# Value tiles of one branch ahead of the convolution, layer 0 modulation beside attention, rope tables in the opening

## The edit

The four mvalue tiles become tiles 10 to 13 and the conv tiles 14 to 21, in both layers. The top-k rounds take the widest block of rows first, start at tile 14 and reach into the ogate tiles. The 24 modulation columns of layer 0 and their transfers move from tiles 22 to 29 into the attention steps 2 to 19; their two buffers now lie where the mLSTM values were. In the opening the first 16 columns come in eight groups of two, the first two weight tiles are loaded ahead of them, the constants come in parts, and the angles and both reduced tables are formed between the groups, ahead of h; the two Sin activations stay at tile 2.

```diff
 MIX1_TILES = ([("latent", c, c) for c in range(2)] + [("rows", 0, 7), ("ikey", 0, 6), ("key", 0, 2), ("iquery", 0, 29)]
-              + [("key", c, 2 + c) for c in range(1, 4)] + [("query", 0, 28)] + [("conv", c, 8 + c) for c in range(8)]
-              + [("mvalue", c, 24 + c) for c in range(4)] + [("value", c, 20 + c) for c in range(4)]
+              + [("key", c, 2 + c) for c in range(1, 4)] + [("query", 0, 28)]
+              + [("mvalue", c, 24 + c) for c in range(4)] + [("conv", c, 8 + c) for c in range(8)] + [("value", c, 20 + c) for c in range(4)]
...
-        iitems = [(tb, h) for tb in range(1, NT) for h in range(HEADS)]
-        IDX0 = CONV0 + 1
+        ranked = [3, 2, 1]
+        iitems = [(tb, h) for tb in ranked for h in range(HEADS)]
+        IDX0 = MV0 + 1
...
-        rounds_at = {13: 1, 14: 4, 15: 4, 16: 4, 17: 4, 18: 4, 19: 5, 20: 5, 21: 4, 22: 4, 23: 4, 24: 4, 25: 1}
+        rounds_at = {14: 3, 15: 2, 16: 2, 17: 2, 18: 2, 19: 2, 20: 2, 21: 3, 22: 3, 23: 5, 24: 5, 25: 5,
+                     26: 3, 27: 3, 28: 3, 29: 3}
...
-        MOD0 = V0
-        mods = [range(0)] * IN1
-        for t in range(MOD0, IN1):
-            w_ = IN1 - MOD0
-            mods[t] = range((t - MOD0) * MODS // w_, (t + 1 - MOD0) * MODS // w_)
+        MOD0 = 2
+        mods_at = {p: range((p - MOD0) * MODS // (STEPS + 1 - MOD0), (p + 1 - MOD0) * MODS // (STEPS + 1 - MOD0))
+                   for p in range(MOD0, STEPS + 1)}
...
+            for n in range(MODS):
+                if n == 0:
+                    sp.wait_ge(mout, MH)
+                if n >= 2:
+                    sp.wait_ge(mod_used, n - 1)
+                sp.dma_start(mod_raw[n % 2][:], a["wmod"][48 * rest_of + MOD_FIRST + n]).then_inc(mod_in[n % 2], 16)
...
             for n, (h, sb) in enumerate(mitems):
...
                 if sb == 0 and n:
                     mweight(n - 1)
-                    for c in mods[OG0 + h - 1]:
-                        modulate(c)
+                    rank(OG0 + h - 1)
...
             for p in range(STEPS + 1):
...
+                for n in mods_at.get(p, ()):
+                    modulate(n)
+            if MODS:
+                dve.wait_ge(mod_used, MODS)
+                ...
             dve.wait_ge(summed, NT)
...
     def prelude(sems, jun):
         def sync(sp):
+            sp.dma_start(posi1[:], a["pos1"].partition_broadcast(P)).then_inc(pos_in, 16)
+            sp.dma_start(m.cst[:, C_FREQ:C_COLS], a["cst"][:, C_FREQ:C_COLS]).then_inc(pos_in, 16)
             sp.dma_start(cbc[:], a["c"].partition_broadcast(P)).then_inc(c_in, 16)
-            for j in range(4):
-                for c in range(cols_per * j, cols_per * (j + 1)):
+            s.loads(sp, 0, 2)
+            for j in range(MOD_FIRST // 2):
+                for c in (2 * j, 2 * j + 1):
                     sp.dma_start(first_mods[:, c, :], a["wmod"][c]).then_inc(cols_in[j], 16)
                 if j == 1:
                     sp.dma_start(m.x[:], a["x"]).then_inc(x_in, 16)
...
         def vector(dve):
-            dve.wait_ge(cst_in, 16)
-            dve.tensor_reduce(side, rot, AX_X, ALU.add).then_inc(side_set, 1)
+            dve.wait_ge(pos_in, 32)
+            rope_angles(dve, table, posi1, ang1)
...
+            tables(0.0, m.sin)
             dve.wait_ge(c_act, 1)
-            for j in range(4):
-                if j == 3:
+            for j in range(MOD_FIRST // 2):
+                if j == 2:
+                    tables(0.25, m.cos)
+                if j == 6:
                     jun.invert(dve, step)
-                dve.wait_ge(cols_in[j], 16 * cols_per)
+                dve.wait_ge(cols_in[j], 32)
```

More of the change, by code:

```diff
@@ L655, in build @@
     og = mx("og", [P, MH, T])
+    vm_at = mx.at
     vm = mx("vm", [P, NT, MH, MD + 1])
+    cc = Arena(nc, mx.at, D * 4)("cc", [P, D])
     wi, ir, fr = mx("wi", [8, T]), mx("ir", [MH, T]), mx("fr", [MH, T])
@@ L681, in build @@
     cbc = Arena(nc, mix0 + 68 * 1024, D * 4)("cbc", [P, D])
-    rmod = Arena(nc, rawb_at, D * 4)("rmod", [P, D])
-    mod_raw = (rmod, mod_raw2[0])
+    mod_raw = [Arena(nc, vm_at + 4 * D * i, 4 * D)(f"mod_raw1{i}", [P, D]) for i in range(2)]
     ang1 = Arena(nc, sel_at, T * 4)("ang1", [P, T])
@@ L693, in build @@
         "latent_sq", "latent_sum", "latent_root", "latent_ready", "sine_ready", "swapped_in0", "swapped_in1", "swapped_in2", "rope_done",
-        "conv_base", "conv_done", "ones_set", "reduced", "rope_order", "order", "act_order",
+        "conv_base", "conv_done", "ones_set", "order", "act_order",
         "c_in", "c_act", "mod_in0", "mod_in1", "mod_used",
@@ L700, in build, with first_mixer @@
         "summed", "root_in", "root", "ascaled", "aturned", "ahead", "late_ready")
-    def first_mixer(sems, t0, h_ready, pa, rest_of=None, angles_in=None):
+    def first_mixer(sems, t0, h_ready, pa, rest_of=None, reduced=None):
         bank_free = sems[0:8]
         (latent_sq, latent_sum, latent_root, latent_ready, sine_ready, swapped_in0, swapped_in1, swapped_in2, rope_done,
-         conv_base, conv_done, ones_set, reduced, rope_order, order, act_order,
+         conv_base, conv_done, ones_set, order, act_order,
          c_in, c_act, mod_in0, mod_in1, mod_used,
@@ L762, in sync @@
                     swap_halves(sp, turns_[r % 3], sines[r % 3], swapped_in[r % 3])
[L763 to L773, removed]
+                if MODS and t == V0 - 4:
+                    sp.wait_ge(gate_sums, 1)
+                    sp.wait_ge(wi_turned, 1)
+                    sp.dma_start(cc[:], a["c"].partition_broadcast(P)).then_inc(c_in, 16)
+            for n in range(MODS):
[4 more added lines that the diff above has]
+                sp.dma_start(mod_raw[n % 2][:], a["wmod"][48 * rest_of + MOD_FIRST + n]).then_inc(mod_in[n % 2], 16)
         def gpsimd(pool):
@@ L816, in index, with token_values @@
                           start=True, stop=True).then_inc(iscore, 1)
+            def token_values(t):
+                kind, c = kinds[t]
+                b0 = 0 if kind == "mvalue" else 4
+                if kind == "mvalue" and c == 0:
+                    claim(0, 1, 2, 3)
+                if kind == "value" and c == 0:
+                    pe.wait_ge(irelu, len(iitems))
+                    pe.wait_ge(cols_ready, 1)
+                for kk in range(2):
+                    s.ready(pe, t0 + t, kk)
+                    k = 2 * c + kk
+                    wc = slice(kk * T, (kk + 1) * T)
+                    for tb in range(NT):
+                        tc = slice(tb * P, (tb + 1) * P)
+                        o = ps[b0 + tb][:]
+                        pe.matmul(o, m.hh[:, k, tc], m.wh[:, t % 2, wc], start=(k == 0), stop=False)
+                        pe.matmul(o, m.hh[:, k, tc], m.wl[:, t % 2, wc], start=False, stop=False)
+                        last = pe.matmul(o, m.hl[:, k, tc], m.wh[:, t % 2, wc], start=False, stop=(k == KD - 1))
+                    last.then_inc(s.slot_done[kk], 1)
+                    if kk == 0 and t in index_at:
+                        index(index_at[t][0])
+                        index(index_at[t][1])
+                if t in index_at:
+                    index(index_at[t][2])
             claim(0, 1)
@@ L829, in tensor @@
             pe.matmul(ps[4][:], ones, m.sq[:, 1, :], start=False, stop=True).then_inc(latent_sum, 1)
-            for t in range(3, MV0):
+            for t in range(3, OG0):
                 kind, c = kinds[t]
+                if kind in ("mvalue", "value"):
+                    token_values(t)
+                    continue
                 if kind in ("query", "iquery"):
@@ L855, in tensor @@
                     index(index_at[t][2])
-                if t == 9:
-                    claim(0)
+                if t == 4:
+                    claim(2)
                     for tb in range(NT):
-                        ins = pe.transpose(ps[0][:, 8 * tb:8 * tb + 8], wi[0:8, tb * P:(tb + 1) * P],
+                        ins = pe.transpose(ps[2][:, 8 * tb:8 * tb + 8], wi[0:8, tb * P:(tb + 1) * P],
                                            ident[0:8, 0:8])
                     ins.then_inc(wi_turned, 1)
[L863 to L887, removed]
+                if t == V0 - 2:
                     pe.wait_ge(irelu, len(iitems))
@@ L1029, in scalar @@
                     act.sem_inc(latent_sq, 1)
-                if t == 2 and angles_in is not None:
+                if t == 2 and reduced is not None:
                     act.wait_ge(reduced, 2)
@@ L1049, in scalar @@
                                    scale=pa[:, A_CW + 24 + c:A_CW + 25 + c]).then_inc(conv_base, 1)
+                    if c == 1:
+                        act.wait_ge(gate_sums, 1)
+                        act.activation(f_row[:], f_row[:], ACT.Exp, scale=-1.0).then_inc(m_exp, 1)
                     if c:
                         silu(c - 1)
-                if kind == "mvalue" and c == 0:
+                    if MODS and c == 6:
+                        act.wait_ge(c_in, 16)
```

(108 more changed lines are left out.)

## The computation

```python
def first_block(x, c, ...):
    c_act = silu(c)
    for l in range(2):
        mod = c_act @ w_mod[l] + b_mod[l]                 # 6144 values: 48 columns of 128
        sh_m, sc_m, g_m, sh_f, sc_f, g_f = split(mod, 6)
        h = rms_norm(x, mix_norm_pre[l]) * (1 + sc_m) + sh_m
        x = x + g_m * rms_norm(hybrid_mixer(h, ...), mix_norm_post[l])
        ...                                               # swiglu with sh_f, sc_f, g_f

def hybrid_mixer(h, ...):
    (cq, k_att, v_att, k_idx, w_idx, q_m, k_m, v_m, o_m, i_m, f_m) = split(h @ w_in)
    cq = rms_norm(cq)                                     # "latent"
    q, q_idx = rope(cq @ w_q_up), rope(cq @ w_qidx_up)    # "query", "iquery"
    k, k_idx = rope(k_att), rope(k_idx)                   # "key", "ikey"
    att = dsa_attention(q, k, v_att, q_idx, k_idx, w_idx) # index scores, top 128 keys, softmax
    qk = silu(causal_dwconv(concat([q_m, k_m])))          # "conv", 4 taps
    hm = mlstm(qk, v_m, i_m, f_m)                         # v_m: "mvalue"; v_att: "value"
    hm = sigmoid(o_m) * rms_norm(hm)                      # "ogate"
    return concat([rms_norm(att), hm]) @ w_out
```

## Where the time went without the edit

| What | Before |
|---|---|
| median of the runs | 3364.57 us |
| profiled execution: its own time / its span | 3365.19 us / 3363.3 us |
| PE, DVE, ACT, POOL busy | 93%, 47%, 38%, 39% |
| granted TensorE clock, mean | 0.962 |
| first product of layer 0's mixer starts (PE) | 48.30 us |
| layer 0: first product of the mixer to first of the late output products | 48.30 to 386.73 us (338.4) |
| layer 1: the same two | 844.00 to 1144.15 us (300.2) |
| layer 1: idle time of PE ahead of the first mvalue product | 6.4 us |
| layer 1: idle time of PE at the scores of the first ogate tile | none shown |

### Its profile

One profiled execution on the slowest core, in us unless ns is written; L12 is line 12 of the kernel. 1 busy time (PEld: TensorE's weight loads), 2 busy tenths in 40 slices (PEclk: granted clock), 3 DMA queues, 4 the chain that ended last, 5 costly groups with the idle time before them and its releaser, 6 DMA issues. The chain is left out here.

```text
span 3363.3 us, 39411 instructions
## 1 busy us (share of the span) xinstructions
PE 3132.9 (93%) x14764; PEld 2468.3 (73%) x14764; DVE 1576.9 (47%) x2533; ACT 1273.5 (38%) x2494; POOL 1306.3 (39%) x1118
## 2 busy tenths in 40 slices
PE   4986989998999989999999998999989999989998
PEld 3665768886766768886877785888868777768886
DVE  6786456621686344211343644554043445355521
ACT  3333532223434432233354433444234534334432
POOL 2332235543332224443442442444434334424443
PEclk9997989999999889999999998999999999989999
DMA  5324126632311113222321121223223211212321
GB/s 205 116 101 150 38 96 243 243 118 83 116 63 51 38 60 101 94 93 83 109 96 39 51 71 61 94 95 100 92 83 101 76 45 51 89 62 95 100 93 71
DMA packets 92397, 316.50 MB, mean 94 GB/s; under 512 B 11952, under 2 KB 12208, under 8 KB 92080
## 3 DMA queue, kind: packets, MB, share of 16 engines
q1 hardware_dynamic: 92208, 313.99, 28.3%
HBM read 301.36 MB, written 2.10 MB: 90 GB/s over the span
## 5 line engine op out<-in xcount | busy, mean ns | idle before, releaser
L184 POOL TENSOR_TENSOR wl<-raw,wh 128x512 fp32r<-128x512 f32 (+1 forms) x952 | 1242.5, 1309 | 1911.8 <-ACT wh L173 1909.5
L173 ACT ACTIVATE wh<-raw 128x512 fp32r<-128x512 f32 (+1 forms) x952 | 587.2, 623 | 1455.1 <-PE bank L203 1356.9
L201 PE MATMUL bank<-hh,wh 128*128 128x512 f32 x2496 | 1006.0, 403 | 65.4 <-DVE hl L458 60.0
L203 PE MATMUL bank<-hh,wl 128*128 128x512 f32 x2496 | 983.8, 394 | 0.0
L202 PE MATMUL bank<-hl,wh 128*128 128x512 f32 x2496 | 983.6, 394 | 0.0
L201 PEld LDWEIGHTS bank<-hh,wh 128*128 128x128 f32 x2496 | 476.2, 191 | 197.8 <-DVE hl L458 66.7
L203 PEld LDWEIGHTS bank<-hh,wl 128*128 128x128 f32 x2496 | 475.2, 190 | 102.4
L202 PEld LDWEIGHTS bank<-hl,wh 128*128 128x128 f32 x2496 | 476.4, 191 | 95.8 <-issue 0.5
L203 PE MATMUL bank<-hidh,wl 128*128 128x512 f32 x704 | 281.1, 399 | 0.0
L202 PE MATMUL bank<-hidl,wh 128*128 128x512 f32 x704 | 277.6, 394 | 0.0
L201 PE MATMUL bank<-hidh,wh 128*128 128x512 f32 x704 | 276.1, 392 | 0.0
(11 more groups left out here) (363 smaller groups left out, 3889.9 us busy)
## 6 DMA issues: line engine op xcount, KB each, us to landing
raw<-in_w SPq DMA_DIRECT2D x444, 512.0 KB, 3.4
mod_raw2a<-in_wmod SPq DMA_DIRECT2D x40, 512.0 KB, 4.6
mod_raw2b<-in_wmod SPq DMA_DIRECT2D x28, 512.0 KB, 4.5
raw<-in_w SPq DMA_DIRECT2D x32, 384.0 KB, 3.0
first_mods<-in_wmod SPq DMA_DIRECT2D x16, 512.0 KB, 13.5
rmod<-in_wmod SPq DMA_DIRECT2D x12, 512.0 KB, 4.1
tmp<-rawb SPq DMA_DIRECT2D x72, 64.0 KB, 2.2
turn<-sine SPq DMA_DIRECT2D x56, 64.0 KB, 2.0
```

The source lines that it names most:

```text
L173: act.activation(self.m.wh[:, t % 2, w_], self.m.raw[:, t % RING, w_], ACT.Copy)\
L184: pool.tensor_tensor(self.m.wl[:, t % 2, w_], self.m.raw[:, t % RING, w_], self.m.wh[:, t % 2, w_].bitcast(F32), ALU.subtract)\
L201: pe.matmul(out, wh, xh, start=start, stop=False)
L203: return pe.matmul(out, wl, xh, start=False, stop=stop)
```

## Forecast, written ahead of the run

The prediction took TensorE to bound the kernel, with gains from its idle stretches in the first mixers and the opening. 6 + 8 + 12 + 26 - 16 = 36 us won gave 3329 us, 3314 to 3345 in 8 of 10 cases.

## Timing with the edit

The edit hardly moved the run time (-0.34%).

| | before | after |
|---|---|---|
| median of the runs (12 each, taken in turn on one chip) | 3365.03 us | 3352.88 us |
| ratio, 95% interval | | 0.9966 [0.9958, 0.9973] |
| profiled execution: its own time / its span | 3365.19 / 3363.3 us | 3351.88 / 3350.1 us |
| granted TensorE clock, mean | 0.962 | 0.960 |

What follows compares the result with a forecast made beforehand.

Steps and rivals of the forecast that it cites:

- Opening: Start of the kernel: VectorE, started early, ends with the transfers; first product moves from 48.3 to about 42, 6 us won.
- Rope tables ahead of h: Wait for the latent: tables formed earlier cut 10.2 us to about 3; with slow products after the gap, 8 us won.
- Values (mvalue) ahead of the conv: Conv to mvalue: PE's 6.4 us idle becomes about 2; with the clock 6 us won per layer, 12 in all.
- First ogate tile: First ogate tile: the 23.6 us PE wait for VectorE, late through modulation, goes; with the clock, 26 us won.
- Attention: Attention: 24 columns at 2.75 us each at best need 66 us from about 321 on; 16 us lost.
- The rival named for a slower kernel: Attention: VectorE stands still through every landing, stage grows some 105 us, time 3418; slower by over 0.2% given 0.04.

## Review

### Why the prediction was wrong

The main cause of the measured outcome: the change wins what its opening wins. The kernel before with the new opening alone measured 0.9963 [0.9949, 0.9977] of the time before, the whole change 0.9966 [0.9958, 0.9973]. All the rest comes to nothing measurable, because TensorE waits for VectorE at both places to which the change brought work or an earlier start. The 28.5 us won at the ogate tiles of layer 0, by taking 24 modulation columns away from them, were paid back with 23.6 us in attention, where TensorE waits for VectorE step by step. The new order of the tiles won nothing in layer 0 and 0.9 us in layer 1, because VectorE is full over the value tiles (27.9 of 30 us). The forecast was 36 us, and 12 were measured.

The rest is a balance of two parts, told by differences of ratios over different chips, each good to some 6 us. With the new opening, order and ranking, but the columns left beside the ogate tiles, the kernel took 0.9994 [0.9980, 1.0007] of the time before: so the order and the ranking lost about 10 us there, of which the trace explains 6.1, and moving the columns brought about 9 back. Point by point:

- **Opening, 6 us expected, 4.7 measured.** The mechanism held, the bound was the wrong one. I let it end with the transfers, but they ran at 406 GB/s from 20 us on and never held VectorE up after the first: it worked without a break from 4.87 us to 40.3 us (tables, 16 columns, a reciprocal), and the first product came at 43.6 us instead of the 42 forecast.
- **Rope tables ahead of h, 8 us expected, 5.9 measured.** The wait for the latent fell from 10.2 to 3.6 us, close to the 3 foreseen for the two Sins and two table loads that stay ahead; but I also counted a gain on the slow products after the gap, and they stayed: the stretch fell by 5.9 us.
- **Values (mvalue) ahead of the conv, 12 us expected in both layers together, 2.6 us lost up to the ogate tiles.** This step failed, and it is the largest miss. The prediction said that PE's 6.4 us wait behind the last conv tile would go, since mvalue banks need no longer wait for conv taps. It did not ask what the tile that now follows the conv, the first value tile, waits for. The value tiles wait for a small copy that stands behind the same taps in VectorE's order, and a wait of 6.35 us came up there; the wait for ScalarE's copies, put at 2 us, took 3.1. With the copy moved ahead, the wait went in both layers and the ogate tiles began 9.5 and 8.4 us sooner, but PE then stood 3.3 us at the first of them, and only 2.2 and 1.5 us remained at their end. With 15 of the 48 ranking rounds (top-k rounds) left out besides, the ogate stretch was back from 50.6 to 44.9 us and the kernel at 0.9924 [0.9909, 0.9938]. So behind the wait stood VectorE's load. An order that frees PE there can't pay while VectorE's own work ends no sooner.
- **First ogate tile, 26 us expected, 28.5 measured.** Right: the 23.6 us wait vanished with the columns, and put back beside these tiles they brought 21.2 us of it again.
- **Attention, 16 us expected to be lost, 23.6 measured.** The mechanism was right, the term was mis-sized by 7.6 us. The pace alone, 66 us for 24 columns from 321 us on, would have ended 8 us after the old end; the other 8 were a guess. The columns took 76 us, from 289.3 to 365.5. Without the 24 columns this stretch took 74.2 us instead of 96.5; with the products but only two transfers, 86.1. So the transfers' pace costs some 10 us (6 by the fastest execution with all columns) and the products some 12, though VectorE had been busy only 34 of 62 us in this stage before. I had counted only the pace, two buffers giving a column each 2.75 us (measured near the end: 2.8 us), and left out that each product of 1.2 us stands in VectorE's order among the instructions for which PE waits, and that the last two columns stand after the last sum and before the normalization, where PE waits 6.9 us.

The landing of a column's transfer beside attention took 3.7 us at the median and 3.2 at the least. The Trainium skill (DMA: Bandwidth & Descriptors, "Anatomy of one DMA") fits, for transfers issued by GpSimd, a fixed 2.0 us plus the bytes at 436 GB/s, which for 512 KB is an estimate of 3.2 us. The fastest landings here, issued by SyncE, agree with it. By that fit 2.0 us of each do not depend on its size; a third buffer, over which they could pass unseen, was not tried.

The rival named for a slower kernel (VectorE stands still through every landing, 105 us) did not happen: all its idle time for these 24 transfers was 13.1 us.

### What to carry to other kernels

When a wait is to be removed by a new order, follow both engines: list what the tile that moves up waits for and what the tile that now stands last waits for, and compare the helper engine's busy share over the stretch with the time that the main engine is to need. Work moved out of one full stretch should go where the helper idles and nothing hangs on it. A stage whose main engine waits for that helper at each step, as attention does, charges nearly the full price, even where the helper was busy little over half the time. Run the parts of a combined change alone: here one part was worth the whole.

### What the runs showed of the hardware that was not expected

The same work of layer 1's attention ran at different granted clocks in different executions. Windows of the changed kernel, then of the one with two transfers only (PEclk is the third number from the end), both beginning 26.0 us after the last mLSTM values:

```profile
1081.40:1101.40 20.00, 17.97 (x140) 14.47 (x138) 11.94 (x35) 12.93 (x36) 0.00 (x0) 1.00 0.00 1
1101.40:1121.40 20.00, 16.39 (x75) 14.29 (x74) 6.94 (x30) 9.42 (x33) 0.00 (x0) 0.56 0.00 0
```

```profile
1076.10:1096.10 20.00, 17.97 (x114) 14.35 (x113) 11.78 (x31) 10.19 (x28) 0.00 (x0) 0.82 0.00 0
1096.10:1116.10 20.00, 19.09 (x90) 16.77 (x88) 6.38 (x28) 8.86 (x32) 0.00 (x0) 0.50 0.01 1
```

From the last mLSTM values to the late products layer 1 took 74.3 us in the one and 81.3 in the other; over all eight traces, 71.5 to 81.5 us, though its work there is the same. In this stage PE works in short products with small gaps, and its clock alternates between its two levels. That can make 10 us of the 10 to 17 us by which runs of one kernel differed on one chip. The runs of the changed kernel point the same way: the nine up to 3355.8 us had a mean granted clock of 0.958 to 0.961, the three above 3360 us one of 0.955 to 0.957. So a single time says little about differences under 10 us here. The Trainium skill (TensorE: Matmul & The Clock Gate, Part 1) says that the number of products at the low level, ahead of the first rise of the clock, varies from run to run of one kernel. These traces show a like variation in the middle of a kernel, over executions of different kernels with the same work in this layer.
